# Seven value fills among the seventeen norm fills of a latent-attention pair: another order

## The edit

The same 24 fills are made in another order for the first pair of each layer. Before, a value fill stood behind norms 1, 3, 5, 7, 9, 11 and 13 (counted from 0). After, value fills stand behind norms 9, 11, 13 and 15, and three behind the last norm, 16. A fill's bank is its place in the order modulo six, so the banks move with it.

```diff
@@ -1572,6 +1572,7 @@
 LA_VALUES = [(NT + 4 * q, 4) for q in range(4)] + [(6, 3), (3, 3), (0, 3)]
 LA_VALUE_STEPS = (3, 5, 7, 9, 11, 14, len(LA_UNITS) + 1)
+LA_FIRST_VALUES = (9, 11, 13, 15)
 LA_SPLIT = 5 * P
@@ -1594,8 +1595,9 @@
     fills, at_step = [], {u: [] for u in range(-1, U + 2)}
     for x, p in enumerate(LA_PREP):
         fills.append(("norm", 0, p, -1))
-        if x % 2 == 1 and x // 2 < len(LA_VALUES):
-            fills.append(("value", 0, LA_VALUES[x // 2], -1))
+        if x in LA_FIRST_VALUES:
+            fills.append(("value", 0, LA_VALUES[LA_FIRST_VALUES.index(x)], -1))
+    fills += [("value", 0, q, -1) for q in LA_VALUES[len(LA_FIRST_VALUES):]]
     for h in range(1, HP):
```

## The program it belongs to

```python
q = (rms_norm(cq_raw, P['mla_q_norm'][l]) @ P['mla_w_uq'][l]).reshape(B, T, MLA_HEADS, MLA_NOPE + MLA_ROPE)
q_nope = rms_norm(q[..., :MLA_NOPE], P['mla_qn_nope'][l])
...
ckv_all = jnp.concatenate([past_ckv, c_kv], axis=1)
kv = (ckv_all @ P['mla_w_ukv'][l]).reshape(B, S, MLA_HEADS, MLA_NOPE + MLA_V)
k_nope = rms_norm(kv[..., :MLA_NOPE], P['mla_kn_nope'][l])
v = kv[..., MLA_NOPE:]
...
o = sweep_queries(lambda qb, pb: chunk_softmax_attn(qb, k, v, pb, k_pos), qf, q_pos)
```

## Baseline

| what | value |
|---|---|
| median of three executions | 4854.69 us (4831.49 to 4855.27) |
| the profiled execution | 4857.2 us, span 4855.6 us |
| mean granted TensorE clock | 0.960 |
| TensorE busy | 4409.6 us (91%) |
| VectorE busy | 2218.3 us (46%) |
| ScalarE busy | 1625.0 us (33%) |
| value products (L1792), raw products (L1773, L1777, L1779), sums (L1785) | TensorE |
| squares L1897, Ln L1904, Exp L1906, value copy L1914 | ScalarE |
| scaling with gains and root (L1992) | VectorE, the last step of a norm fill |

### Its profile

How to read it: one execution, slowest core, us unless ns; L and a number is a source line. 1 busy time by engine, 2 the same in 40 slices (tenths; PEclk the granted TensorE clock), 3 DMA queues, 4 the chain that set the end, 5 groups by cost and what they waited for, 6 DMA issues and landing times. The chain is left out here.

```text
span 4855.6 us, 75921 instructions
## 1 busy us (share of the span) xinstructions
PE 4409.6 (91%) x29552; PEld 3049.7 (63%) x29552; DVE 2218.3 (46%) x4656; ACT 1625.0 (33%) x3862; POOL 731.2 (15%) x940
## 2 busy tenths in 40 slices
PE   5989897989889989999968999879898899899999
PEld 2656655657666667777436566656576666677774
DVE  2455655245524463434224555542455344535342
ACT  3324333345533342112033233333455334421110
POOL 0010010000001005543000100100000100155430
PEclk8999999999999999999989999989999999999999
DMA  5110110210021113232240101111100211223222
GB/s 223 27 17 26 25 28 24 74 51 20 16 73 63 56 46 107 94 105 74 75 185 22 33 10 25 28 40 58 51 20 16 82 54 56 73 84 110 88 78 69
DMA packets 152509, 292.71 MB, mean 60 GB/s; under 512 B 51769, under 2 KB 77625, under 8 KB 146818
## 3 DMA queue, kind: packets, MB, share of 16 engines
q1 hardware_dynamic: 152034, 283.07, 18.2%
q10 hardware_dynamic: 112, 4.72, 0.3%
HBM read 240.40 MB, written 52.06 MB: 60 GB/s over the span
## 5 line engine op out<-in xcount | busy, mean ns | idle before, releaser
L1041 PE MATMUL banks<-hT,w_piece 128*128 128x384 f32 x1536 | 550.8, 500 | 10.4 <-ACT raw L1145 10.2
L1041 PEld LDWEIGHTS banks<-hT,w_piece 128*128 128x128 f32 x1536 | 282.2, 195 | 181.3 <-issue 16.3
L2226 PE MATMUL banks<-hT,w_piece 128*128 128x384 f32 x1056 | 354.1, 489 | 1.5 <-ACT sb_gate_raw L2336 1.5
L2226 PEld LDWEIGHTS banks<-hT,w_piece 128*128 128x128 f32 x1056 | 196.1, 190 | 141.4 <-issue 16.6
L2577 PE MATMUL banks<-hT,mergedT 128*128 128x512 f32 x576 | 247.5, 592 | 0.0
L1992 DVE SCALAR_TENSOR_TENSOR keysT<-banks,gains,rstd 64x128 f32<-64x128 f32 (+1 forms) x272 | 112.1, 412 | 250.4 <-ACT rstd L1906 247.9
L2623 DVE TENSOR_TENSOR gate_quarters<-gate_kept,banks 128x288 f32<-128x288 f32 x144 | 65.4, 454 | 306.3 <-PE banks L2518 301.3
L2586 ACT ACTIVATE gate_kept<-banks 128x288 f32<-128x288 f32 x144 | 59.0, 410 | 434.8 <-PE banks L2518 434.8
L2577 PEld LDWEIGHTS banks<-hT,mergedT 128*128 128x128 f32 x576 | 109.4, 190 | 137.0 <-issue 136.8
L2398 DVE TENSOR_TENSOR_SCAN left<-pass,zero 128x384 f32<-128x384 f32 (+7 forms) x144 | 190.5, 1323 | 5.0
L2623 DVE TENSOR_TENSOR branch_quarters<-branch_kept,banks 128x288 f32<-128x288 f32 x144 | 65.4, 454 | 267.2 <-PE banks L2518 267.1
(11 more groups left out here) (393 smaller groups left out, 9476.2 us busy)
## 6 DMA issues: line engine op xcount, KB each, us to landing
w_piece<-in_w_cols SPq DMA_DIRECT2D x66, 512.0 KB, 4.4
w_ada<-in_w_ada SPq DMA_DIRECT2D x24, 1024.0 KB, 9.6
w_gate_ahead<-in_w_cols SPq DMA_DIRECT2D x48, 512.0 KB, 4.2
w_branch<-in_w_br SPq DMA_DIRECT2D x96, 256.0 KB, 2.8
w_gate<-in_w_cols SPq DMA_DIRECT2D x48, 512.0 KB, 4.2
y_branch<-y_gated SPq DMA_DIRECT2D x12, 1152.0 KB, 8.5
sb_cached_keysT<-in_sbkT SPq DMA_DIRECT2D x8, 1024.0 KB, 7.3
sb_cached_values<-in_sbv SPq DMA_DIRECT2D x8, 1024.0 KB, 5.2
```

The source lines that it names most:

```text
L1041: last = mm(dst, w[0 if kind in ("k", "v") else 1][:, k, :], hT[:, k, c], start=(k == 0), stop=(k == KD - 1))
L2226: last = mm(ps[:, bank[n], 0:TG], w_of[wn][:, k, :], hT[:, k, TG * g:TG * g + TG], start=(k == 0), stop=(k == KD - 1))
```

## Measured

Change in run time: +0.67%.

The kernel with the other order took 4884.35 us (median; 4879.06 to 4890.17), the kernel before 4854.98 us in the same comparison: ratio 1.0067, 95% interval 1.0049 to 1.0085, that is 24 to 41 us slower.

The account below looks back on a forecast made before the run. Bound by a loop of waits over the ring of banks: 18.6 us lost in two layers, less perhaps 1 us a layer at the end, about 18 us in all, gave 4872 us, 8 times in 10 between 4859 and 4888.

Parts of the forecast that it names:

- The step that named the loop: First pair's preparation: bound by a loop over the ring of banks, 3.93 us a turn before the change, not by an engine.
- the order term: First pair's preparation: every norm behind the sixth costs a whole turn; 9.3 us lost per layer, 18.6 in two.
- the pieces: First layer: fills 6 to 9 15.9 us, to fill 14 10.9, fills 14 to 19 14.2, fill 20 to scores 10.9.
- The step that failed: Row of norms: the lower TensorE clock was not in the 4872 us, only named as the strongest way to a clear slowdown.
- the rival: Row of norms: TensorE, idle over half of each turn, gets the lower clock; products double; 4886 us; no own chance.
- The credit at the end: Ahead of the scores: values behind the last norm shorten TensorE's 6.09 us idle time, worth perhaps 1 us a layer.

## Afterwards

### Why the prediction was right on the loop and short on the clock

The forecast said 4872 us, some 18 us slower (0.4%), and gave a slowdown of over 0.5% a chance of 0.32, one within 0.5% a chance of 0.64. Measured was 4884 us, 29 us slower (24 to 41), or 0.7%: inside the stated range, but in the less likely class. The main cause is that the new order puts ten norm fills in a row, so that only one fill instead of two passes in each 3.92 us of a loop of waits: 22.7 of the 32.4 us that the preparation of the first pair lost in the two layers. The other 9.7 us are the lower TensorE clock that came with the idle times of that loop.

**The step that named the loop held.** The forecast was that the preparation is bound by a loop and not by an engine: a square waits for the sums of the norm two before it, which TensorE issues behind the next raw product, and the bank for the product after that comes free only behind that square, a root and a scaling. With norms in a row this loop lets one fill through per turn, that is, per passage round the loop; a value fill between them, which needs neither square nor sums, uses the shadow. The trace after shows turns of 3.92 us with 2.36 us of TensorE idle in each. Two edits show the link: with four square buffers instead of two in the new order the kernel took 4839.9 us, and with the sums issued one fill earlier 4845.3 us, against 4884.4 us for the change alone. The preparations, 68.2 and 70.5 us with the change alone, took 50.4 and 51.9 us with the earlier sums, and at most 55.2 and 52.4 with the four buffers (read at a clock of 0.73 and 0.83). Neither edit touched the order, the ring of banks, the late first value or the three values at the end.

**The size of the order term was some 4 us short.** The forecast put it at 9.3 us a layer, 18.6 in two. With four added products in each of six idle times of the changed order, so that TensorE kept busy and the granted clock was 1.00 through the row of norms, the preparation took 64.5 and 64.6 us, 10.9 and 11.9 us more than before, 22.7 us in all, and the kernel 4872.5 us. In its first layer the four turns of fills 6 to 9 took 16.2 us where the forecast had 15.9, and no other piece was off by more than 0.6 us; the pieces together were 1.5 us short, in each layer. The remaining 1.0 us is the second layer before, which had taken 52.7 us and not 53.7. The forecast's total does not quite add up either: 18.6 us less a credit of 2 is 16.6, and it said about 18.

**The step that failed is the clock.** The forecast let TensorE keep its full clock through the row of norms in the likeliest case and named the lower clock only as the rival, at 14 us above its forecast. It came, and cost 9.7 us in the two preparations: 3.7 and 6.0 us, the difference between the changed kernel and the run with the added products, one profiled execution of each. In the first layer, after 15.1 us in which TensorE was busy 5.6 us, the granted clock went to 0.51 for 17.4 us, and a value product of 1.95 us took 3.78; in the second layer it fell earlier, already in the first turn. The rival's form was right and its price somewhat high, as the lower clock did not last through the whole row in either layer. That its 4886 us lies so near the measured 4884 is partly luck, as its price too high by some 4 us met an order term too small by as much. The Trainium skill, page "TensorE: Matmul & The Clock Gate", section "A second HAM failure mode: psum-queue depth-cycling", describes a bf16 kernel that cycles through PSUM banks and whose frequent short idle times between groups of products let the clock swing between its two levels. The traces of this float32 kernel agree: 2.36 us idle ahead of each fill, and the granted clock 1.00, then 0.51, then 0.99.

**The credit at the end was not paid.** The forecast gave back about 1 us a layer, because value fills behind the last norm shorten the idle time ahead of the scores. The idle time did shrink, from 6.09 to 2.93 us, but the first scores still took 1.96 us for 16 instructions, as before. They took 1.10 us in the run with the added products, behind an idle time of 2.90 us, and with the sums issued one fill earlier 1.67 us in the first layer and 1.09 in the second, behind 3.27 us in both. So the idle time just before them did not decide their clock; what did is not shown.

**Where the loss isn't.** With the seven value fills behind norms 9 to 15 and none behind the last, the kernel took 4887.4 us: the end of the order is not needed for the loss. With four value fills behind norms 1, 3, 5 and 7 as before and only the three others behind the last norm, it took 4890.0 us: the late first value is not needed either. The two edits that removed the loss kept both. All the slow orders have a row of norms, and that is what they share. With four square buffers in the old order the kernel took 4852.1 us (ratio 0.9970 to 1.0001), so that the buffers are worth little where values stand between the norms.

**Open:** with four square buffers in the new order the kernel came out 18 to 40 us below the old one by the ratio (five executions, from 4818 to 4861 us), and 18 us by the medians. Moving the sums earlier gained 3 to 13 us, of which 4.1 us lie in its two preparations. The trace of the kernel with four buffers was taken at a lower clock throughout, so it does not show how much its preparations gained, nor where the rest lies.

### What to carry to other kernels

In a software pipeline over a ring of buffers, write down the loop of waits around the shortest ring, and count how many items go through one turn: a reordering that keeps all work and all engines' loads can halve that count. Here the cheap items that skip a stage, the value fills, were worth most between the costly ones; before moving such items, shorten the lag of the stage that the others wait for (here, one fill earlier for the sums brought 4884 back to 4845 us). When a reordering leaves TensorE idle in short, repeated gaps, price its products at the lower clock as well.

### What was not expected of the hardware

Stretches with no change differed between profiled executions by half of the effect studied: the first preparation began at 1008.6 us in the kernel before, and in six others, whose work up to there is the same, at 999.3 to 1015.4 us. A view of the stretch from 400 to 600 us, where TensorE is busy 182 us in both kernels, shows a granted clock of 0.96 before and 0.92 after. Kernel before:

```profile
400.00:600.00 200.00, 181.73 (x2075) 125.99 (x2069) 117.14 (x303) 72.35 (x192) 20.51 (x18) 0.96 0.10 21
```

Kernel after:

```profile
400.00:600.00 200.00, 182.15 (x1910) 123.27 (x1906) 113.42 (x288) 70.37 (x183) 20.51 (x18) 0.92 0.10 21
```

The counts (1910 against 2075 rows) tempt one to read a slower kernel here, but they do not follow the clock. In the kernel with one value fill behind each of norms 9 to 15 the same stretch has as few, 1919 rows, at a clock of 0.97. And from 200 to 400 us it was the other way round, 2286 rows after at a clock of 0.97 against 2156 before at 0.93. By 600 us both kernels were equally far, with 4945 and 4941 rows in all. So a loss of 10 to 30 us is better read from the length of the stage that changed than from the span, and neither a single span nor the clock or count of a fixed stretch of time says much on its own.
